# First stage without GpSimd: VectorE takes its work, ScalarE scales five of eight shift-and-scale pieces

### What is the reference?

```python
def _layer(x, c, ...):
    B, T, _ = x.shape
    mod = jnp.einsum('bd,de->be', jax.nn.silu(c), w_ada) + b_ada
    shift, scale, gate = jnp.split(mod, 3, axis=-1)
    h = _rmsnorm(x, norm_g) * (1 + scale[:, None]) + shift[:, None]
    z = jnp.einsum('btd,de->bte', h, w_in)
    q, k, v, f_logit, g_a, glu_in, g_b, m_a, m_b = jnp.split(z, _split_points(), axis=-1)
...
    merged = jax.nn.sigmoid(m_a) * p_a + jax.nn.sigmoid(m_b) * p_b
    out = jnp.einsum('btd,de->bte', merged, w_out)
    x = x + gate[:, None] * out
```

### What does the change do?

GpSimd does nothing in the eight groups. Of the eight `w_ada` pieces of a group, pieces 0 to 4 are scaled in place by ScalarE (two passes of 512 columns each); VectorE adds pieces 0 and 1 into `ada_acc` in one instruction of 1024 columns and then pieces 2, 3 and 4 in one each; pieces 5, 6 and 7 are multiplied and accumulated by VectorE as before. The normalisation of x, the remainders of h and of the `kv0` weights go to VectorE, between the pieces. ScalarE's order is: pieces 0 and 1 of group g, high part of the first `kv0` piece of group g-1, first h tile of g-1, piece 2, second h tile, pieces 3 and 4, high part of the second `kv0` piece. The `kv0` pieces stand at the same two places of the stream in every group.

```diff
+SCALED = 5
+ADA_DONE = [1, 1] + list(range(2, SCALED)) + [SCALED - 1 + 2 * i for i in range(1, PIECES - SCALED + 1)]
+ADA_STEPS = ADA_DONE[-1]
...
             stream.append(("ada", g, q))
-            ready = (1, 4) if g > 1 else (4, 6)
-            if g and q in ready:
-                stream.append(("kv0", g - 1, ready.index(q)))
+            if g and q in (1, 4):
+                stream.append(("kv0", g - 1, (1, 4).index(q)))
...
-                    sp.wait_ge(ada_step, KT * g + CK * (q + 1))
+                    sp.wait_ge(ada_step, ADA_STEPS * g + ADA_DONE[q])
...
-            def x_normed(k):
-
-                pool.tensor_tensor(x_t[:, k], x_t[:, k], rstd_x[:], ALU.mult).then_inc(xn_ready, 1)
-
-
-            pool.wait_ge(rstdx_ready, 1)
-            for k in range(4):
-                x_normed(k)
-            def weights_low(k):
-
-                n = WHERE["kv0", k // 2, k % 2]
-                pool.wait_ge(hi_ready, SPLIT[n] + 1)
-                pool.tensor_tensor(w_lo[:, n % RING, 0:KV0_W], w_raw[:, n % RING, 0:KV0_W], w_hi[:, SPLIT[n] % PARTS, 0:KV0_W].bitcast(F32),
-                                   ALU.subtract).then_inc(kv0_lo_ready, 1)
-
-            def hidden_low(k):
-                pool.wait_ge(h_hi_ready, k + 1)
-                pool.tensor_tensor(h_lo[:, k], x_t[:, k], h_hi[:, k].bitcast(F32), ALU.subtract).then_inc(h_lo_ready, 1)
-
-            for g in range(GROUPS):
-                weights_low(2 * g)
-                if g < GROUPS - 1:
-                    hidden_low(2 * g)
-                    hidden_low(2 * g + 1)
-                if 2 * g + 4 < KT:
-                    x_normed(2 * g + 4)
-                weights_low(2 * g + 1)
-                if 2 * g + 4 < KT:
-                    x_normed(2 * g + 5)
-
...
+            act.wait_ge(silu_c, 1)
+
+            def scaled(g, q):
+
+                n = WHERE["ada", g, q]
+                act.wait_ge(*slot_landed(n))
+                for kk in range(CK):
+                    k = CK * q + kk
+                    w = w_raw[:, n % RING, CW * kk:CW * (kk + 1)]
+                    act.activation(w, w, ACT.Copy, scale=c_silu[:, k:k + 1]).then_inc(ada_scaled, 1)
+
+            def hidden(k):
+
+                act.wait_ge(mod_ready, k // 2 + 1)
+                act.wait_ge(xn_ready, k + 1)
+                for slots, shift in ((slice(0, SHARED), shift_s), (slice(SHARED, WIN), shift_c)):
+                    act.activation(x_t[:, k, slots], x_t[:, k, slots], ACT.Identity, scale=scale_c[:, k:k + 1], bias=shift[:, k:k + 1]).then_inc(h_ready, 1)
+                act.wait_ge(h_ready, 2 * k + 2)
+                act.activation(h_hi[:, k], x_t[:, k], ACT.Copy).then_inc(h_hi_ready, 1)
 
             for g in range(GROUPS):
-                hi(WHERE["kv0", g, 0])
-                act.wait_ge(mod_ready, g + 1)
-                for k in (2 * g, 2 * g + 1):
-                    act.wait_ge(xn_ready, k + 1)
-                    for slots, shift in ((slice(0, SHARED), shift_s), (slice(SHARED, WIN), shift_c)):
-                        act.activation(x_t[:, k, slots], x_t[:, k, slots], ACT.Identity, scale=scale_c[:, k:k + 1], bias=shift[:, k:k + 1]).then_inc(h_ready, 1)
-                    act.wait_ge(h_ready, 2 * k + 2)
-                    act.activation(h_hi[:, k], x_t[:, k], ACT.Copy).then_inc(h_hi_ready, 1)
-                hi(WHERE["kv0", g, 1])
+                scaled(g, 0)
+                scaled(g, 1)
+                if g == 0:
+                    act.wait_ge(masks_ready, 4)
+                    act.wait_ge(x_summed, 1)
+                    act.activation(rstd_x[:], ps[:, B_SS], ACT.Sqrt, scale=1.0 / D, bias=eps_c[:]).then_inc(rms_root, 1)
+                else:
+                    hi(WHERE["kv0", g - 1, 0])
+                    hidden(2 * g - 2)
+                scaled(g, 2)
+                if g:
+                    hidden(2 * g - 1)
+                scaled(g, 3)
+                scaled(g, 4)
+                if g:
+                    hi(WHERE["kv0", g - 1, 1])
+                else:
+                    act.wait_ge(const_in, CONSTS)
+                    act.wait_ge(wf_zeroed, 1)
+                    act.activation(wf[:, :, 32:32 + H], wf_in[:], ACT.Copy).then_inc(wf_hi_ready, 1)
+
+                    act.wait_ge(zeroed, 2)
+                    act.wait_ge(gp_done, 1)
+                    act.activation(g_rows[0:H, WIN:KEYS], ps[0:H, 0:2].rearrange("p b n -> p (b n)")[:, 0:PAST0], ACT.Copy).then_inc(g_hi_ready, 1)
+                    act.wait_ge(mask_landed, 16)
+                    act.activation(g_rows[64:65, :], mask_in[64:65, :], ACT.Copy).then_inc(g_ready, 1)
+            hi(WHERE["kv0", GROUPS - 1, 0])
+            hidden(KT - 2)
+            hidden(KT - 1)
+            hi(WHERE["kv0", GROUPS - 1, 1])
...
+            def ada_first(g):
+
+                first, second = WHERE["ada", g, 0], WHERE["ada", g, 1]
+                dve.wait_ge(ada_scaled, CK * (SCALED * g + 2))
+                dve.tensor_tensor(ada_acc[:, g % 2].rearrange("p i c -> p (i c)"), w_raw[:, first % RING], w_raw[:, second % RING],
+                                  ALU.add).then_inc(ada_step, 1)
+
             def ada(g, q):
 
-                n = WHERE["ada", g, q]
+                n, acc_g = WHERE["ada", g, q], ada_acc[:, g % 2]
+                if q < SCALED:
+                    dve.wait_ge(ada_scaled, CK * (SCALED * g + q + 1))
+                    dve.wait_ge(ada_step, ADA_STEPS * g + ADA_DONE[q - 1])
+                    dst = acc_g.rearrange("p i c -> p (i c)")
+                    dve.tensor_tensor(dst, dst, w_raw[:, n % RING], ALU.add).then_inc(ada_step, 1)
+                    return
                 dve.wait_ge(*slot_landed(n))
                 for kk in range(CK):
                     k = CK * q + kk
-                    dst, w = ada_acc[:, g % 2, k % 2], w_raw[:, n % RING, CW * kk:CW * (kk + 1)]
-                    if k < 2:
-                        ins = dve.tensor_scalar(dst, w, c_silu[:, k:k + 1], None, ALU.mult)
+                    if q == SCALED:
+                        dve.wait_ge(ada_step, ADA_STEPS * g + ADA_DONE[q - 1])
                     else:
-                        dve.wait_ge(ada_step, KT * g + k - 1)
-                        ins = dve.scalar_tensor_tensor(out=dst, in0=w, scalar=c_silu[:, k:k + 1], in1=dst, op0=ALU.mult, op1=ALU.add)
-                    ins.then_inc(ada_step, 1)
+                        dve.wait_ge(ada_step, ADA_STEPS * g + ADA_DONE[q - 1] - 1 + kk)
+                    dve.scalar_tensor_tensor(out=acc_g[:, kk], in0=w_raw[:, n % RING, CW * kk:CW * (kk + 1)], scalar=c_silu[:, k:k + 1],
+                                             in1=acc_g[:, kk], op0=ALU.mult, op1=ALU.add).then_inc(ada_step, 1)
+
+            def x_normed(k):
+
+                dve.wait_ge(rstdx_ready, 1)
+                dve.tensor_tensor(x_t[:, k], x_t[:, k], rstd_x[:], ALU.mult).then_inc(xn_ready, 1)
+
+            def weights_low(k):
+
+                n = WHERE["kv0", k // 2, k % 2]
+                dve.wait_ge(hi_ready, SPLIT[n] + 1)
+                dve.tensor_tensor(w_lo[:, n % RING, 0:KV0_W], w_raw[:, n % RING, 0:KV0_W], w_hi[:, SPLIT[n] % PARTS, 0:KV0_W].bitcast(F32),
+                                  ALU.subtract).then_inc(kv0_lo_ready, 1)
+
+            def hidden_low(k):
+
+                dve.wait_ge(h_hi_ready, k + 1)
+                dve.tensor_tensor(h_lo[:, k], x_t[:, k], h_hi[:, k].bitcast(F32), ALU.subtract).then_inc(h_lo_ready, 1)
 
...
             for g in range(GROUPS):
-                for q in range(PIECES):
-                    ada(g, q)
-                    if g == 0 and q == 4:
-                        dve.wait_ge(rms_root, 1)
-                        dve.reciprocal(rstd_x[:], rstd_x[:]).then_inc(rstdx_ready, 1)
-                    if g == 0 and q == 6:
-                        dve.wait_ge(const_in, CONSTS)
-                        dve.tensor_scalar(q_gs[:], qk_g[:, 0:1], SCALE, None, ALU.mult).then_inc(qgs_ready, 1)
-                        dve.wait_ge(wf_hi_ready, 1)
-                        dve.tensor_tensor(wf[:, :, 32 + H:32 + 2 * H], wf_in[:], wf[:, :, 32:32 + H].bitcast(F32), ALU.subtract).then_inc(wf_ready, 1)
-                    if g == 1 and q == 0:
-
-                        dve.wait_ge(g_hi_ready, 1)
-                        step(dve.tensor_copy(g_full[:].rearrange("p (b n) -> p b n", b=2), ps[0:H, 0:2]))
-                        dve.tensor_tensor(g_rows[32:32 + H, WIN:KEYS], g_full[:, 0:PAST0], g_rows[0:H, WIN:KEYS].bitcast(F32), ALU.subtract).then_inc(g_ready, 1)
-                    if g and q == 1:
-                        mods(g - 1)
-                    if g >= 2 and q == 6:
-                        f_added(g - 2)
+                ada_first(g)
+                if g:
+                    mods(g - 1)
+                ada(g, 2)
+                if g == 0:
+                    dve.wait_ge(rms_root, 1)
+                    dve.reciprocal(rstd_x[:], rstd_x[:]).then_inc(rstdx_ready, 1)
+                ada(g, 3)
```

(52 more changed lines are left out.)

### What did one profiled run look like?

The page is one execution under the profiler, slowest core; times in us unless marked ns, Lnnn a source line. Parts: engine busy times, 40 slices in busy tenths (PEclk is TensorE's granted clock), DMA queues, the critical chain, the costliest instruction groups (busy, mean ns, idle before and its releaser), DMA issues.

```text
span 740.9 us, 7917 instructions; the slowest of 8 cores (726.5 to 740.9 us)
## 1 busy us (share of the span) xinstructions
PE 610.9 (82%) x2758; PEld 427.4 (58%) x2758; DVE 580.5 (78%) x572; ACT 403.8 (54%) x474; POOL 387.5 (52%) x223
## 2 busy tenths in 40 slices
PE   5146987888997979796979999999993999098995
PEld 4035766666765646474747776776642655055563
DVE  3999999996869785948497987887994687088883
ACT  4332222223777765857576564748670894166671
POOL 2254655763015454655465999999996000013364
PEclk9557989898999989898999999999996999699998
DMA  8993879797998886969687967768991896499991
GB/s 255 322 324 115 250 247 299 254 291 262 285 329 242 260 290 213 306 197 321 216 303 249 303 199 238 250 223 290 309 363 72 281 335 186 142 330 349 331 348 44
DMA packets 57486, 193.09 MB, mean 261 GB/s; under 512 B 10793, under 2 KB 11049, under 8 KB 56786
## 3 DMA queue, kind: packets, MB, share of 16 engines
q1 hardware_dynamic: 57446, 192.58, 79.8%
HBM read 191.22 MB, written 1.34 MB: 260 GB/s over the span
## 4 chain that ended last, share of the span: by engine, by line
POOL 25%; PE 22%; DVE 21%; issue 12%; DMA 9%; SPq 5%; ACT 4%; POOLq 0%; DVEq 0%; ACTq 0%
POOL acc L683 12%; POOL taps L677 10%; DVE ada_acc L899 9%; DMA w_raw<-in_w 9%; PE ps L1395 7%; DVE w_lo L886 5%; PE ps L1425 4%; SPq L597 3%; ACT w_hi L705 2%; PE ps L1312 2%; PE ps L1220 2%; PE ps L1412 2%; POOL mg L690 2%; PE ps L1201 2%; DVE sq L1057 2%
## 5 line engine op out<-in xcount | busy, mean ns | idle before, releaser
L886 DVE TENSOR_TENSOR w_lo<-w_raw,w_hi 128x1024 fp32r<-128x1024 f32 x226 | 316.5, 1439 | 82.7 <-ACT w_hi L705 82.3
L705 ACT ACTIVATE w_hi<-w_raw 128x1024 fp32r<-128x1024 f32 (+1 forms) x242 | 244.9, 1046 | 151.7 <-DMA w_raw<-in_w_kv 68.7
L666 POOL TENSOR_TENSOR gate_acc<-gate_acc,w_raw 128x1024 f32<-128x1024 f32 x30 | 92.9, 3105 | 120.6 <-ACT w_raw L714 120.5
L899 DVE SCALAR_TENSOR_TENSOR ada_acc<-w_raw,c_silu,ada_acc 128x512 f32<-128x512 f32 x112 | 124.2, 1169 | 1.0 <-DMA w_raw<-in_w 0.8
L1395 PE MATMUL ps<-w_hi,h_hi 128*74 128x512 f32 (+1 forms) x288 | 117.3, 407 | 1.9 <-DVE w_lo L886 1.8
L1395 PE MATMUL ps<-w_hi,h_lo 128*74 128x512 f32 (+1 forms) x288 | 113.7, 395 | 0.0
L1395 PE MATMUL ps<-w_lo,h_hi 128*74 128x512 f32 (+1 forms) x288 | 113.4, 394 | 0.0
L683 POOL TENSOR_TENSOR acc<-taps,acc 128x296 f32<-128x296 f32 x58 | 86.5, 1491 | 0.0
L677 POOL TENSOR_TENSOR taps<-ext,conv_w 128x296 f32<-128x296 f32 x62 | 73.7, 1190 | 4.7
L690 POOL TENSOR_TENSOR mg<-mg_a,mg_b 74x512 f32<-74x512 f32 x4 | 18.6, 4657 | 108.7 <-DVE mg_b L1142 108.7
L642 POOL TENSOR_TENSOR w_lo<-w_raw,w_hi 128x896 fp32r<-128x896 f32 x16 | 44.0, 2753 | 37.9 <-ACT w_hi L705 37.9
(11 more groups left out here) (194 smaller groups left out, 971.3 us busy)
## 6 DMA issues: line engine op xcount, KB each, us to landing
w_raw<-in_w SPq DMA_DIRECT2D x322, 512.0 KB, 7.7
w_raw<-in_w_kv SPq DMA_DIRECT2D x16, 448.0 KB, 10.0
past_v<-in_past_v SPq DMA_DIRECT2D x8, 576.0 KB, 9.4
x_t<-in_x SPq DMA_DIRECT2D x4, 1024.0 KB, 10.9
past_k<-in_past_k SPq DMA_DIRECT2D x8, 512.0 KB, 5.8
b_gate<-in_b_gate SPq DMA_DIRECT2D x1, 592.0 KB
x_own<-in_x_own SPq DMA_DIRECT2D x1, 592.0 KB
out_y<-y_out SPq DMA_DIRECT2D x4, 148.0 KB
```

The lines of the kernel that those rows point to most:

```text
L666: pool.tensor_tensor(dst, dst, w_raw[:, WHERE["gate", k, half] % RING], ALU.add).then_inc(gate_step, 1)
L705: act.activation(w_hi[:, s % PARTS, 0:w], w_raw[:, n % RING, 0:w], ACT.Copy).then_inc(hi_ready, 1)
L886: dve.tensor_tensor(w_lo[:, n % RING, 0:w], w_raw[:, n % RING, 0:w], w_hi[:, s % PARTS, 0:w].bitcast(F32), ALU.subtract).then_inc(lo_ready, 1)
L899: ins = dve.scalar_tensor_tensor(out=dst, in0=w, scalar=c_silu[:, k:k + 1], in1=dst, op0=ALU.mult, op1=ALU.add)
```

### What were the times without the change?

| | |
|---|---|
| time, median of 3 runs | 742.54 us (739.26 to 755.5) |
| profiled execution: own time of its slowest core (span) | 740.9 us |
| spans of the eight cores | 726.5 to 740.9 us |
| busy: TensorE, VectorE, ScalarE, GpSimd | 610.9, 580.5, 403.8, 387.5 us |
| DMA | 193.09 MB, mean 261 GB/s |

### What was predicted before the run?

A ring through ScalarE, VectorE and TensorE's sums was to bound each group: 20.7 us against 18.8. Seven groups cost 13 us, group zero about 3; group one and the tail return about 2 each: 741 becomes 753, range 739 to 761.

### Did it help?

Run time went up by 1.1%.

The changed kernel takes 751.12 us in the median against 743.8 us before: ratio 1.0109, interval 1.0076 to 1.0142. The ratio is that of the fast executions alone, the medians are of all nine. It is slower by 7 to 8 us, and the forecast was 753.

The account below looks back on a forecast made before the run.

Parts of the forecast that it names:

- GpSimd's work stretches VectorE's passes, and without it they are quick: VectorE's accumulating passes in the groups: 0.73 us each while GpSimd stands still, 1.27 each while it runs.
- VectorE can add piece 3 only 5.7 us after shift and scale: In each group, ScalarE's two h tiles and scalings of pieces two and three delay VectorE's start on piece three some 5.7 us.
- Behind that VectorE has about 12 us left: VectorE's remaining work in a group: adds 2.4 us, six passes 4.4, remainders and normalisations 5, some 0.4 for f.
- 20.7 us a group: Time of one group in the changed kernel, summed along the ring of waits, against 18.8 us before.
- TensorE's sums take 2.6 to 2.9 us: The column sums behind VectorE's work in each group take 2.6 to 2.9 us.
- The first stage ends 12 us later: The stage with the eight groups ends about 12 us later than in the kernel before.
- Group zero: First group: about 3 us more, with ScalarE's root ahead of its third piece and work that the next group did before.
- Group one: Second group: gives back 2 of the about 3 us that the first group costs more.
- The tail: End of the first stage: gives back about 2 us, with quick remainders instead of GpSimd's.
- Everything behind the stage shifts by as much: The kernel behind the first stage: all of it shifts by the stage's delay, about 12 us.
- 741 becomes 753: Whole kernel: 741 us before becomes 753 us; chance of slower by over 2% 0.29, within 2% 0.63.
- way to the other side: Whole kernel 727 us: ScalarE's two waits hidden, VectorE's 15 us plus 1.5 for sums set the group; faster by over 2%: 0.08.

### Why was the prediction right?

The main cause: the change makes VectorE wait for ScalarE twice in every group, 3.05 and 1.64 us, because ScalarE scales pieces 2 and 3 only behind the h tiles of the group before, which need that group's shift and scale. So the steps of one group close to a ring: shift and scale, ScalarE's tiles and scalings, VectorE's adds and passes, TensorE's sums, and from these the next shift and scale. A group went from 18.84 to 20.43 us. Four runs bear this out. With pieces 2 and 3 scaled ahead of the h tiles and all else as changed, the kernel took 741.9 us, 0.7% less than the kernel before in the same runs (746.5). With GpSimd's work moved to VectorE but no scaling by ScalarE it took 728.2 us, 2.2% less. With the scaling alone and GpSimd at its old work it took 765.3 us, 2.8% more. With TensorE's sums nine matmuls earlier it stayed at 753.2 us, and a group at 20.3.

| kernel | us | group, us | VectorE busy, 60 to 165 us |
|---|---|---|---|
| before, in the same runs | 746.5 | 18.84 | 100.7 |
| the change | 751.1 (743.8 before, in its own runs) | 20.43 | 74.4 |
| the change, pieces 2 and 3 scaled early | 741.9 | 18.86 | 77.7 |
| the change, sums nine matmuls earlier | 753.2 | 20.30 | 74.3 |
| GpSimd's work to VectorE alone | 728.2 | 17.72 | 92.0 |
| scaling alone | 765.3 | 20.71 | 68.9 |

The groups are those of the slowest core. Over the eight cores, from one first factor step to the next and in the mean of six, a group took 18.2 to 18.7 us before, 20.4 to 20.8 in the change, 18.0 to 19.9 with the early scaling, 16.5 to 17.7 with GpSimd's work moved alone and 20.5 to 21.1 with the scaling alone.

Read down the table: the busy time of VectorE and the time of the kernel do not go together. Before, VectorE's busy time was the group. In the change it is not, and taking passes off it buys nothing while it waits.

The steps of the prediction, one by one:

- GpSimd's work stretches VectorE's passes, and without it they are quick: right. In 60 to 165 us the mean pass took 1.152 us before and 0.742 us with GpSimd still. It is not the transfers: with GpSimd's work moved alone, the DMA engines were busier than before (0.89 against 0.77 of the time) and the pass took 0.746 us. The Trainium skill, "SBUF — State Buffer", section "Who interferes with whom", says that a VectorE instruction with two SBUF inputs contends with a GpSimd instruction that reads SBUF. The trace agrees: with GpSimd back at work beside the scaling the pass took 1.248 us. A half of the change was therefore a gain, and the other half hid it. The passes before, and with the scaling alone:

```profile
L899 DVE SCALAR_TENSOR_TENSOR ada_acc<-w_raw,c_silu,ada_acc 128x512 f32<-128x512 f32 x80 | 87.4, 1152 | 0.0
...
L941 DVE SCALAR_TENSOR_TENSOR ada_acc<-w_raw,c_silu,ada_acc 128x512 f32<-128x512 f32 x30 | 35.8, 1248 | 0.5
```

- VectorE can add piece 3 only 5.7 us after shift and scale: right, 5.9 us measured (107.52 to 113.44).
- Behind that VectorE has about 12 us left: 11.1 us (113.44 to 124.52). Then 2.65 us until the sums are read (127.17) and 0.8 us of factor steps. The prediction gave 20.7 us a group; 20.43 was measured. Its terms as written add up to about 21.1, so the part of VectorE, 12 where 11.1 were measured, is the one that was too long.
- TensorE's sums take 2.6 to 2.9 us: the 2.65 us agree by luck. The sums themselves took 1.84 us, and 0.8 us ahead of them were a wait for TensorE's 30 matmuls, which the prediction did not have in the ring.
- The first stage ends 12 us later: too much, 7.9 us were measured (the copies behind the stage start at 194.93 before and 202.85 after). Group zero costs 2.0 us and not 3 (its sums start at 40.99 before, 42.95 after). Group one was priced as one of seven slower groups with 2 us given back, nil in sum, but it became 1.2 us shorter, 22.5 before (40.99 to 63.51) and 21.3 after (42.95 to 64.29). The other six groups gave 9.7 us, where 1.9 each would have been 11.4. The tail returned 2.5 us, where 2 were forecast.
- Everything behind the stage shifts by as much: about so. 7.9 us in the stage stand against 1.09%, about 8 us, of the measured ratio. The two profiled executions differ by less, 5.6 us (740.9 and 746.5), so there the part behind the stage was 2.3 us shorter.
- 741 becomes 753: that 751.1 was measured, only 2 us off, is in part luck. The forecast added 12 us to the 740.9 us of the profiled execution; the kernel before took 743.8 us in the median and the change added 7 to 8. A base that was 3 us low and a rise that was 4 us high nearly cancel.

The prediction's way to the other side, 727 us if ScalarE's two waits are hidden, was not reached by scaling pieces 2 and 3 early: that hid half of VectorE's wait (11.9 us of 105 left, of 23.5) and gave 741.9 us. What stays open is how much of the 13.7 us between this early-scaled kernel and the one without scaling comes from needing the pieces earlier. In the early-scaled kernel ScalarE waits 43.2 us of 105 for pieces to land, and the queue waits for TensorE to free the 12 slots that they land in; no run had more slots.

### What carries over to other kernels?

Work given to an idle engine can cost more than it saves when its place in that engine's order sits behind something that depends on the result: follow one turn of the loop from the step that closes it, and add up the in-order engines on the way. Where a change has two halves, time each alone: here one, with the new order of the stream, was worth 2.2%, and the other cost it and 1.1% more. And two engines that slow each other show it in the mean time of one instruction, in stretches with and without the other.

### What did the runs show of the hardware?

TensorE's sixteen sum matmuls take 1.70 us straight behind a row of matmuls (in the chain of waits; 1.84 in the timeline) and 3.58 us after a long idle time: in the changed kernel the first sums start at 42.95 us, in a stretch granted 0.50 to 0.52 of the clock, the lower of its two levels (1.2 of 2.4 GHz).

```profile
20.00:40.00 20.00, 2.07 (x2) 0.50 (x2) 15.29 (x17) 15.18 (x23) 0.00 (x0) 0.50 1.00 328
40.00:60.00 20.00, 7.40 (x27) 6.56 (x28) 12.68 (x19) 11.23 (x19) 0.00 (x0) 0.52 0.66 216
```

These are windows of the changed kernel: busy time of TensorE, its weight loads, VectorE, ScalarE and GpSimd in us, then the granted clock, the DMA share and GB/s. TensorE had two matmuls in the first 20 us of them. With the scaling alone the sums took 3.6 us in five of seven groups, and that sits in the ring, where the forecast had reckoned with 2.6 to 2.9 us.

A step of VectorE on 128x2 elements took 1.38 us on average in the kernel before (line 918, 60 to 165 us) and 0.23 us with GpSimd still: the smallest instruction shows such a wait best. Two rows of the kernel before, GpSimd's and VectorE's:

```profile
103.60 2.10 POOL L642 TENSOR_TENSOR w_lo<-w_raw,w_hi 128x896 fp32r<-128x896 f32 x1 [6.09 <-ACT w_hi L705]
...
103.94 1.78 DVE L918 TENSOR_SCALAR shift_s<-shift_c,fresh 128x2 f32<-128x2 f32 x1
```

The small step ends at 105.72 us, and GpSimd's whole instruction at 105.70. Of the six such steps in that stretch five began while GpSimd made a `w_lo`, and all five ended within 0.05 us of its end; the sixth found GpSimd idle and took 0.23 us.
